# The feed-forward down projection as seven block products instead of eight

### What does this kernel compute?

```python
def conv_ffn(h, conv_prev, w_ffn_in, conv_w, conv_b, w_down):
    T = h.shape[1]
    a, up = jnp.split(h @ w_ffn_in, [D_FF], axis=-1)
    ext = jnp.concatenate([conv_prev.astype(a.dtype), a], axis=1)
    conv = conv_b + sum(conv_w[j] * ext[:, j:j + T] for j in range(CONV_W))
    return (jax.nn.silu(conv) * up) @ w_down, ext[:, T:]
...
        ffn, conv_prompt = conv_ffn(h1, jnp.zeros((BATCH, CONV_W - 1, D_FF), h1.dtype), *ffn_w)
        h = layer_norm(DN_ALPHA * h1 + ffn, ln2_g, ln2_b)
```

### What was edited?

The prompt part of the product is cut into 2 x 2 blocks: G by rows (tokens 0 to 511 and 512 to 1023) and by even and odd channel blocks, `w_down` by even and odd channel blocks and by column halves. Seven products of the blocks and their sums give the four blocks of the result: `H_PARTS` names the operands (g: `g_res`, w: `w_down`, s: sums of G, t: sums of `w_down`), 11 steps and 4 row tiles each, 77 steps in all. The sums of `w_down` are made on GpSimd in stage e's program, which runs while stage d computes, in 22 pieces, and go to `t_res` in HBM; the sums of G are made on GpSimd in stage g, every second block, and go to `s_res`. The split operands lie in a ring of 11, raw slots are six for the first 24 steps and four after that. ScalarE keeps the first product (`hp1`), and VectorE adds up the others as each ends. The decode rows keep their 22 accumulation steps, now in the first 22 steps, with their activations fetched in parts. The norms of all prompt tiles come at the end of VectorE's program, those of the upper four row tiles while the seventh product runs; the seventh product takes its row tiles 0 and 1 together, then 2, then 3. All `y` stores of the prompt are issued by SyncE.

```diff
+        t_mix = [at(f"t_mix{i}", [P, 4, 256], E0 + 107168 + 4096 * i) for i in range(2)]
+        t_res = nc.dram_tensor("t_res", (FC // 2, P, 4, 512), F32, kind="Internal").ap()
+        mix_loaded = [sem(f"mix_loaded{i}") for i in range(2)]
+        mix_stored = [sem(f"mix_stored{i}") for i in range(2)]
+        mix_step = sem("mix_step")
+        T_STORED = 16 * (FC // 2)
+        def load_mix(sp, n):
+            j, e = divmod(n, 2)
+            for o in range(2):
+                k = P * (2 * j + o)
+                src = ins["w_down"][k:k + P, :].rearrange("p (c n) -> p c n", c=2)[:, :, 256 * e:256 * e + 256]
+                sp.dma_start(t_mix[e][:, 2 * o:2 * o + 2, :], src).then_inc(mix_loaded[e], 16)
+        def move_w(sp):
+            sp.wait_ge(prep_act, act_at[index[prep[-1]] + 1])
+            sp.wait_ge(prep_dve, dve_at[index[prep[-1]] + 1])
+            load_mix(sp, 0)
+            load_mix(sp, 1)
+            for n in range(FC):
+                j, e = divmod(n, 2)
+                if 1 <= n < FC - 1:
+                    sp.wait_ge(mix_stored[1 - e], 16 * ((n - 1) // 2 + 1))
+                    load_mix(sp, n + 1)
+                sp.wait_ge(mix_step, n + 1)
+                sp.dma_start(t_res[j, :, :, 256 * e:256 * e + 256], t_mix[e][:, :, :]).then_inc(mix_stored[e], 16)
+        def mix_w(pool, n):
+            j, e = divmod(n, 2)
+            b11, b12, b21, b22 = [t_mix[e][:, i, :] for i in range(4)]
+            pool.wait_ge(mix_loaded[e], 32 * (j + 1))
+            pool_settle(nc.gpsimd.tensor_tensor(b11, b12, b11, sub))
+            pool_settle(nc.gpsimd.tensor_tensor(b12, b22, b12, sub))
+            pool_settle(nc.gpsimd.tensor_tensor(b22, b22, b11, sub))
+            nc.gpsimd.tensor_tensor(b21, b21, b22, sub).then_inc(mix_step, 1)
...
         def sp_e(sp):
             sp.wait_ge(prep_done, index[("qn", 3, 2)] + 1)
             sp.dma_start(wide[:, :], ins["c_wide"]).then_inc(mla_loaded, 16)
+            move_w(sp)
...
             out_of_psum(pool, prep[-1])
             load_rotary(0)
+            for n in range(11):
+                mix_w(pool, n)
             pool.wait_ge(score_done, N_ATT // 2)
             load_rotary(1)
+            for n in range(11, 22):
+                mix_w(pool, n)
...
+            for e in range(2):
+                act.wait_ge(mix_stored[e], T_STORED)
...
-            sp.wait_ge(h1_turned, 2 * NT)
+            sp.wait_ge(op_split, split_count(FC - 1, 5))
             for m in range(2):
                 load_d(sp, m)
+            sp.wait_ge(g_stored, 16 * (FC - 3))
+            sp.dma_start(g_dec[0][:, 0:NJ - 1, :], g_res[0:FC - 2:2, :, 0:NS].rearrange("k p t -> p k t")).then_inc(old_loaded, 16)
             store_gated(sp, FC - 2)
...
+        def load_g(pool, j):
+            pool.wait_ge(g_stored, 32 * j + 32)
+            pool.dma_start(g_mix[:, :, :].rearrange("p (k h) t -> p k (h t)", h=2),
+                           g_res[bass.ds(2 * j, 2), :, NS:NS + SEQ].rearrange("k p t -> p k t")).then_inc(g_mix_loaded, 16)
+        def mix_g(pool, j):
+            pool.wait_ge(g_mix_loaded, 16 * j + 16)
+            a11, a21, a12, a22 = [g_mix[:, i, :] for i in range(4)]
+            nc.gpsimd.tensor_tensor(a22, a21, a22, add).then_inc(mix_step, 1)
+            pool.wait_ge(mix_step, FC + 4 * j + 1)
+            nc.gpsimd.tensor_tensor(a21, a11, a21, sub).then_inc(mix_step, 1)
+            pool.wait_ge(mix_step, FC + 4 * j + 2)
+            nc.gpsimd.tensor_tensor(a11, a22, a11, sub).then_inc(mix_step, 1)
+            pool.wait_ge(mix_step, FC + 4 * j + 3)
+            nc.gpsimd.tensor_tensor(a12, a12, a11, sub).then_inc(mix_step, 1)
+            pool.wait_ge(mix_step, FC + 4 * j + 4)
+            pool.dma_start(s_res[bass.ds(j, 1), :, :, :].rearrange("a p c t -> p (a c) t"), g_mix[:, :, :]).then_inc(g_mix_stored, 16)
+        def mix_stored_wait(pool, j):
+            pool.wait_ge(g_mix_stored, 16 * j + 16)
...
+            def mixing(c, j):
+                refill(c)
+                load_g(pool, j)
+                pool.wait_ge(acc_out, acc_count(c, C22))
+                mix_g(pool, j)
                 keep(c)
+                mix_stored_wait(pool, j)
...
-        H_GROUPS = ((1, 2, 3), (4, 5, 6), (7, 8))
-        PAIRS = ((3, 0, 1), (2, 3, 0), (1, 2))
...
+        RING, HALVES = 11, 2
+        NJ = FC // HALVES
+        ring_hi = [at(f"ring_hi{i}", [P, D], E0 + 8192 * i, F32R) for i in range(RING)]
+        ring_lo = [at(f"ring_lo{i}", [P, D], E0 + 8192 * i + 4096, F32R) for i in range(RING)]
+        d_raw = [at(f"d_raw{i}", [P, 3 * 512], E0 + o) for i, o in enumerate((113312, 119456, 90112, 96256, 148416, 154560))]
...
+        H_PARTS = ((("g", 0, G_LOW), ("w", 0)), (("g", 1, G_LOW), ("w", 1)), (("s", 0), ("t", 3)), (("s", 3), ("t", 0)),
+                   (("s", 1), ("t", 1)), (("s", 2), ("w", 1)), (("g", 1, G_HIGH), ("t", 2)))
+        SET_X, SET_Y = (6, 7, 0, 1), (2, 3, 4, 5)
+        H_BANKS = (SET_X, SET_X, SET_Y, SET_X, SET_Y, SET_X, SET_Y)
+        H_FIRST = (True, False, True, True, False, False, False)
+        DEC_BANK, TURN_BANK = 4, 5
+        N_PARTS = len(H_PARTS)
+        NK = N_PARTS * NJ
+        raw_slot, raw_turn, raw_prev, seen = [], [], [], {}
+        for m in range(NK):
+            i = m % 6 if m < 2 * NJ + 2 else m % 4
+            raw_slot.append(i)
+            raw_turn.append(sum(1 for q in raw_slot[:-1] if q == i))
+            raw_prev.append(seen.get(i))
+            seen[i] = m
+        def raw_free(eng, m):
+            if m < 2 * NJ:
+                eng.wait_ge(d_used, m + 1)
+            else:
+                eng.wait_ge(d_split, m + 1)
+        def used(eng, m):
+            p, j = divmod(m, NJ)
+            if p < 2:
+                eng.wait_ge(d_used, m + 2)
+            elif j < NJ - 1:
+                eng.wait_ge(d_used, 2 * NJ + (p - 2) * (NJ - 1) + j + 1)
+            else:
+                eng.wait_ge(part_done, 4 * p + 4)
...
         def load_d(sp, m):
-            g, k = h_steps[m]
-            c, n = step_cols(g)
...
+            p, j = divmod(m, NJ)
+            a, b = H_PARTS[p]
+            x, done = d_raw[raw_slot[m]], d_loaded[raw_slot[m]]
+            if a[0] == "g":
+                sp.wait_ge(g_stored, 16 * (2 * j + a[1] + 1))
+                src = g_res[2 * j + a[1], :, a[2]]
+            else:
+                sp.wait_ge(g_mix_stored, 16 * (j + 1))
+                src = s_res[j, :, a[1], :]
+            sp.dma_start(x[:, 0:512], src).then_inc(done, 16)
+            if b[0] == "w":
+                k = P * (2 * j + b[1])
+                if p < 2:
+                    sp.dma_start(x[:, 512:1536], ins["w_down"][k:k + P, :]).then_inc(done, 16)
+                else:
+                    sp.dma_start(x[:, 512:1024], ins["w_down"][k:k + P, 512:1024]).then_inc(done, 16)
+            else:
+                sp.wait_ge(mix_stored[0], T_STORED)
+                sp.wait_ge(mix_stored[1], T_STORED)
+                sp.dma_start(x[:, 512:1024], t_res[j, :, b[1], :]).then_inc(done, 16)
         def step_high(act, m):
-            g, k = h_steps[m]
-            act.wait_ge(d_loaded[m % RAW], 32 * (m // RAW + 1))
...
+            act.wait_ge(d_loaded[raw_slot[m]], 32 * (raw_turn[m] + 1))
+            nc.scalar.activation(ring_hi[m % RING][:, :], d_raw[raw_slot[m]][:, 0:1024], ACT.Copy).then_inc(d_high, 1)
         def step_low(dve, m):
-            g, k = h_steps[m]
             dve.wait_ge(d_high, m + 1)
-            n = step_cols(g)[1]
-            nc.vector.tensor_tensor(g_lo[m % SPL][:, 0:n], g_raw[m % RAW][:, 0:n], g_hi[m % SPL][:, 0:n].bitcast(F32), sub)
...
+            nc.vector.tensor_tensor(ring_lo[m % RING][:, :], d_raw[raw_slot[m]][:, 0:1024], ring_hi[m % RING][:, :].bitcast(F32),
                                     sub).then_inc(d_split, 1)
...
         def sp_h(sp):
-            sp.wait_ge(prod_done, product_count(FC - 1, 1))
-            load_d(sp, 2)
...
             sp.wait_ge(prod_done, product_count(FC - 1, 6))
-            for i in range(2):
-                sp.wait_ge(h1_stored[i], 16 * (5 - i))
...
+            for m in range(2, NK):
+                if raw_prev[m] is not None:
+                    raw_free(sp, raw_prev[m])
+                load_d(sp, m)
+                if m == 3:
+                    sp.wait_ge(g_stored, 16 * (FC - 1))
+                    sp.dma_start(g_dec[0][:, NJ - 1, :], g_res[FC - 2, :, 0:NS]).then_inc(old_loaded, 16)
+                if m == 4:
                     store_gated(sp, FC - 1)
-                load_d(sp, m)
-                if h_steps[m] == (0, FC - 1):
...
+                if m == 6:
                     sp.wait_ge(g_stored, 16 * FC)
-                if h_steps[m] in Y_LOAD_AT:
-                    j = Y_LOAD_AT[h_steps[m]]
...
+                    sp.dma_start(g_dec[1][:, :, :], g_res[1:FC:2, :, 0:NS].rearrange("k p t -> p k t")).then_inc(f_loaded[0], 16)
+                    for i in range(2):
```

(243 more changed lines are left out.)

188 lines of the change are left out of this document (58 added, 130 removed).

### What does the profiler show before the change?

The page is one execution under the profiler, slowest core; times in us unless marked ns, Lnnn a source line. Parts: engine busy times, 40 slices in busy tenths (PEclk is TensorE's granted clock), DMA queues, the critical chain, the costliest instruction groups (busy, mean ns, idle before and its releaser), DMA issues.

```text
span 1596.9 us, 28979 instructions
## 1 busy us (share of the span) xinstructions
PE 1524.3 (95%) x11157; PEld 1282.9 (80%) x11157; DVE 932.9 (58%) x1761; ACT 667.0 (42%) x1283; POOL 164.9 (10%) x265
## 2 busy tenths in 40 slices
PE   5999999889899999999999999999999999999994
PEld 5989998656666666666889999999999998877683
DVE  6615302655555555556678777777777764454485
ACT  2245322543356543343224555555555433332251
POOL 2100000210000024430110000000000000000030
PEclk9999999889899999999999999999999999999997
DMA  7221101201100047763223222222222247545492
GB/s 248 87 68 58 54 27 41 71 6 51 41 2 28 2 187 241 248 228 115 93 87 87 80 80 80 80 75 71 68 78 80 80 149 252 185 152 189 150 301 80
DMA packets 108805, 171.50 MB, mean 107 GB/s; under 512 B 9786, under 2 KB 75192, under 8 KB 108680
## 3 DMA queue, kind: packets, MB, share of 16 engines
q1 hardware_dynamic: 93882, 117.74, 23.3%
q0 software_dynamic: 14688, 52.43, 9.5%
q10 hardware_dynamic: 144, 0.07, 0.0%
HBM read 142.59 MB, written 27.62 MB: 107 GB/s over the span
## 4 chain that ended last, share of the span: by engine, by line
PE 67%; DVE 4%; ACT 2%; issue 1%; POOL 0%; ACTq 0%; DVEq 0%; POOLq 0%
PE ps L2261 9%; PE ps L2260 9%; PE ps L2259 9%; PE ps L210 8%; PE ps L211 7%; PE ps L212 7%; PE ps L1268 4%; PE ps L1627 3%; PE ps L1305 2%; PE ps L1606 2%; PE ps L1653 2%; PE ps L1282 2%; PE ps L2783 1%; ACT sprob L1723 1%; DVE sst_m L1802 1%
## 5 line engine op out<-in xcount | busy, mean ns | idle before, releaser
L2259 PE MATMUL ps<-t_hi,op_hi 128*128 128x266 f32 (+1 forms) x672 | 192.3, 286 | 2.4 <-DVE gap_hi L2483 2.4
L2261 PE MATMUL ps<-t_hi,op_lo 128*128 128x266 f32 (+1 forms) x672 | 192.8, 287 | 0.0
L2260 PE MATMUL ps<-t_lo,op_hi 128*128 128x266 f32 (+1 forms) x672 | 192.7, 287 | 0.0
L210 PE MATMUL ps<-w_hi,hT_hi 128*128 128x256 f32 (+2 forms) x504 | 142.4, 282 | 3.3 <-DVE hT_lo L324 3.3
L2261 PE MATMUL ps<-h1T_hi,op_lo 128*128 128x266 f32 x504 | 144.1, 286 | 0.0
L2260 PE MATMUL ps<-h1T_lo,op_hi 128*128 128x266 f32 x504 | 143.4, 285 | 0.0
L2259 PE MATMUL ps<-h1T_hi,op_hi 128*128 128x266 f32 x504 | 143.4, 284 | 0.0
L210 PE MATMUL ps<-d_hi,g_hi 128*128 128x512 f32 x352 | 140.8, 400 | 1.2 <-issue 1.2
L212 PE MATMUL ps<-w_hi,hT_lo 128*128 128x256 f32 (+2 forms) x504 | 141.6, 281 | 0.0
L211 PE MATMUL ps<-w_lo,hT_hi 128*128 128x256 f32 (+2 forms) x504 | 141.6, 281 | 0.0
L211 PE MATMUL ps<-d_lo,g_hi 128*128 128x512 f32 x352 | 138.9, 395 | 0.0
(11 more groups left out here) (351 smaller groups left out, 3455.4 us busy)
## 6 DMA issues: line engine op xcount, KB each, us to landing
d_raw<-in_w_down SPq DMA_DIRECT2D x66, 512.0 KB, 3.6
f_raw<-in_w_ffn_in SPq DMA_DIRECT2D x88, 256.0 KB, 3.4
g_res<-gap_lo SPq DMA_DIRECT2D x22, 528.0 KB, 3.6
g_raw<-g_res SPq DMA_DIRECT2D x44, 192.0 KB, 3.8
w_raw<-in_w_in SPq DMA_DIRECT2D x6, 1024.0 KB, 5.3
xs<-in_x_prompt SPq DMA_DIRECT2D x8, 512.0 KB, 4.0
h_res<-xs POOLq DMA_DIRECT2D x8, 512.0 KB, 3.0
wo_raw<-in_w_o SPq DMA_DIRECT2D x2, 2048.0 KB, 8.8
```

The costliest lines, as they stand in the source:

```text
L210: nc.tensor.matmul(out, ah, bh, start=start, stop=False)
L2259: nc.tensor.matmul(o, ah, bh, start=FIRST_IN[q] and k == 0, stop=False, skip_group_check=again)
L2260: nc.tensor.matmul(o, ah, bl, start=False, stop=False, skip_group_check=again)
L2261: last = nc.tensor.matmul(o, al, bh, start=False, stop=k == 3, skip_group_check=again)
```

### How long did it take before?

| what | value |
| --- | --- |
| median of 3 runs (lowest to highest) | 1595.57 us (1593.41 to 1598.77) |
| the profiled execution's own time / its span | 1598.74 us / 1596.9 us |
| TensorE matmul busy | 1524.3 us, 95% |
| VectorE / ScalarE / GpSimd busy | 58% / 42% / 10% |
| three matmul groups of stage h, 352 each | 140.8, 138.9, 138.7 us |
| DMA, mean over the span | 107 GB/s |
| `d_raw` load, 512 KB, issue to landing | 3.6 us, 66 times |
| `g_raw` load, 192 KB, issue to landing | 3.8 us, 44 times |

### What was predicted before the run?

TensorE was taken to bound stage h, where the change acts. From 1595.6 us, 30.8 us for matmuls and 2 us for the tail came off; 3 us of stalls and 1 us for attention were added: 1567 us, range 1558 to 1580.

### Did it help?

Faster: a run takes 1.7% less time than it did.

The changed kernel took 1568.23 us (median of 8 runs, 1563.59 to 1573.11) beside 1595.88 us for the kernel before (8 runs, 1593.37 to 1598.84): a ratio of 0.9826, 95% interval 0.9808 to 0.9843, or 27.7 us less (25 to 31 us), which is 1.7%.

What follows compares the result with a forecast made beforehand.

Steps and rivals of the forecast that it cites:

- The count of matmuls: Stage h, bound by TensorE: 924 matmuls instead of 1,056; the 132 that go lie on the path, worth 30.8 us.
- The price from starts, not durations: Stage h: matmuls overlap, so one costs the 0.233 us between starts, not the 0.39 us in its row.
- Stalls at the start of the stage: Start of stage h: step 2 loads only after stage g's last product; landing 3.6 us, then casts; 3 us of stalls.
- The attention chain slowed by the GpSimd sums: Decode attention: sums of w_down fit GpSimd's empty time but slow the chain through shared queues and ports; 1 us.
- The sums of the activations under a full TensorE: The sums of G run while TensorE is full and cost nothing.
- The tail: After the last matmul: VectorE's end, 10.1 us behind, comes about 6 to 8 us behind; 2 us off.
- The rival, slots that turn around too slowly: Stage h's 77 steps each cost over 0.4 us more, and GpSimd work delays decode attention: 1600 us; slower 0.04.
- what the forecast kept as it is: Rest of stage h beside the 512-column matmuls: 19 us, left unchanged; the decode products and transposes stay.

### Why was the prediction right?

It said 1567 us, range 1558 to 1580, from a sum of four terms; measured were 1568.2 us. The sum was 28.8 us less, measured 27.7 us. The main term was right and shown; that the total came within 1.2 us is partly luck, since a gain of 4.3 us that it left out was made up by smaller losses, also left out or set too low.

- **The count of matmuls: right, and the main cause.** The claim was that the stage of the down projection (stage h) is bound by TensorE, so that 132 fewer matmuls of 512 columns save 132 x 0.233 = 30.8 us. The kernel before, with 132 matmuls simply left out, took 1565.3 instead of 1596.1 us, 30.7 us less; the changed kernel with 132 put in again took 1596.8 us, the same as the kernel before (ratio 1.0007). So the gain is the eighth of the matmuls, and the rest of the change sums to about zero or a small loss.
- **The price from starts, not durations: right.** A matmul's row says 0.39 us; by that the change would have been worth 51 us. The distance between starts, 0.233 us, gave the 30.7 us that leaving out 132 matmuls saved.
- **Stalls at the start of the stage: right in size (3 us), half right in kind.** 4.2 us of waits stand against 1.2 us before. Two of them (1.5 us) are the foreseen ones, loads that can start only at the end of the up projection. The DMA engines are then full, at 320 to 420 GB/s, and a 512 KB piece lands in 7.5 us, where 3.6 us were counted on; before, too, the pieces of that time took 6.0 us. The other two (2.7 us) were not foreseen: transposes wait for ScalarE to empty their bank, and its copy stands in program order behind a cast whose load is late.
- **The attention chain slowed by the GpSimd sums: mechanism partly right, size too small.** Said were 1 us, through queues and ports; it was 2.3 us. With the sums narrowed to one column and their loads and stores kept, the stretch from the first gather of the decode cache to the end of the prompt scores was back at 156.9 us from 159.2: it is GpSimd's arithmetic in the way of VectorE, and none of it the queues. The Trainium skill, page "SBUF — State Buffer", section "SBUF: two separate sides", says that VectorE and GpSimd share one pair of ports as an exclusive lock, held for a whole instruction, when the VectorE instruction runs in a two-port mode or reads two SBUF inputs. The trace agrees in kind: a VectorE copy of 227 ns took up to 727 ns, and without the sums at most 255. In which mode that copy ran, no run here shows.
- **The sums of the activations under a full TensorE: said to be free, nearly so.** VectorE's casts in the up projection stretch up to 1.8 us from 0.68, and its busy share in a 100 us stretch rises from 71 or 72% to between 79 and 81%, but TensorE is 100% busy and stands ahead; from a mark in its first blocks to its end the up projection lasts 0.1 us longer.
- **The tail: direction right, reason wrong.** The step was that VectorE's backlog, there before, would go since one half tile is all that follows the last matmul: the time from the last matmul to VectorE's end would shrink from 10.1 us to 6 to 8. It became 11.6. The norms of all eight row tiles stand behind the last cast in VectorE's program, which ends at 1521 us; the last four take 5.2 us each, of which 1.0 us is a wait for GpSimd's part of the norm, and they end at 1558.5 us while the matmuls end at 1546.9. Only at 1553.2 us does VectorE take the last matmul's result. Without the norms of the first four tiles VectorE ended 5.4 us after the last matmul, and the tail fell from 20.4 to 14.2 us. What follows VectorE's last instruction shortened from 11.5 to 8.8 us, which made the tail 1.2 us shorter after all (2 us were forecast); why was not tried.
- **A term that was missing: the pitch.** The matmuls that stay were taken at their old price. Averaged over the stage they start every 0.2275 us instead of every 0.2322 us, from the 23rd step on every 0.2267 us; that is 924 x 0.0047 = 4.3 us less. It hid the waits. Making the high and low parts at most three steps ahead of TensorE, instead of eleven, did not bring the old pitch back, so it isn't the lead. Nor is it the new order of the row tiles: the kernel before already had both levels. In its last group a step with its operands in the third of the three split slots started its matmuls every 0.227 us, and one in the first or second slot every 0.233 or 0.234 us, with the same order and the same lead. These slots differ in where they lie in SBUF, and all eleven of the new ring have 0.227 us from the 23rd step on; what about the place does it was not tried.
- **The rival, slots that turn around too slowly, 1600 us:** refuted. It needed more than 0.4 us lost in each of the 77 steps; after the first nine steps TensorE has no wait in the stage.

The stage adds up to -30.7 (132 x 0.2322) -4.3 (pitch) +3.0 (waits) = -32.0 us, beside -30.8 measured, from 265.1 to 234.3 us. The 1.2 us between them lie in what the forecast kept as it is, 19 us of decode products, transposes and restarts, and are not assigned further.

### What carries over to other kernels?

Price a pipelined instruction by the distance between two starts, and check with the old kernel less that many instructions: here the price said 30.8 us, the old kernel without them was 30.7 us faster, and the rewrite of the whole stage saved 27.7 us. Look at that distance slot by slot too: an estimate from the two levels is that the old stage's 1,056 matmuls, all at 0.2267 instead of 0.2322 us, would save 5.8 us; it was not tried. Where one engine is the bound up to the end, look at what stands last in the program of the others: some 6 us here hang on the row of norms behind VectorE's last cast, not on TensorE. Compare runs by stretches between marks when an untouched stretch scatters by more than the effect.

### What did the runs show of the hardware?

- The same 512-column float32r matmul, weights loaded anew each time, at a granted clock of 1.00 (the 2.4 GHz level), started every 0.227 us or every 0.233 to 0.234 us, and which it was went with the slot of its operands. In the kernel before, the 12 intervals of a step took 2.73 us in the third slot of three (from 1530.64 us), 2.80 in the first and 2.81 in the second:

```profile
1530.64 0.39 PE L210 MATMUL ps<-d_hi,g_hi 128*128 128x512 f32 x1
...
1533.37 0.39 PE L210 MATMUL ps<-d_hi,g_hi 128*128 128x512 f32 x1
...
1536.17 0.40 PE L210 MATMUL ps<-d_hi,g_hi 128*128 128x512 f32 x1
...
1538.98 0.39 PE L210 MATMUL ps<-d_hi,g_hi 128*128 128x512 f32 x1
```

- In the changed kernel the 0.227 us held with and without casts beside it, and with three or eleven steps of lead.
- At a granted clock of 0.50 (the 1.2 GHz level) the same matmul started every 0.427 us. In two runs of the changed kernel's variants the level fell for some 3 us after TensorE had waited 3.4 us and 2.0 us; in a third it had waited 2.3 us and the granted clock stayed at 1.00.
- The core's DMA moved 320 to 420 GB/s in each stretch of 5 us between 1315 and 1345 us, and the 512 KB pieces issued between 1311 and 1375 us landed in 7.6 us (median). In the kernel before they landed in 6.0 us when issued between 1311 and 1327 us, where it moved up to 411 GB/s, and in 3.6 us between 1330 and 1400 us. One stretch after (the last three columns are granted clock, DMA share, GB/s):

```profile
1340.00:1345.00 5.00, 5.00 (x35) 3.36 (x28) 2.72 (x2) 3.37 (x5) 1.65 (x2) 1.00 1.04 417
```

- GpSimd and VectorE slow each other both ways: GpSimd's 512-column sum took about 1.3 us at the least, and 2.25 us where it ran beside VectorE's 1024-column cast of 1.22 us. GpSimd's rows after, and below them the VectorE row:

```profile
1309.20 1.28 POOL L2591 TENSOR_TENSOR g_mix<-g_mix 128x512 f32<-128x512 f32 x1
...
1310.56 2.25 POOL L2593 TENSOR_TENSOR g_mix<-g_mix 128x512 f32<-128x512 f32 x1
```

```profile
1310.45 1.22 DVE L2732 TENSOR_TENSOR ring_lo<-d_raw,ring_hi 128x1024 fp32r<-128x1024 f32 x1
```
